# Loads around the output projection put in line, operand sums cut in quarters and moved, first w_up weight sums made by GpSimd

### What does this kernel compute?

```python
def mixer_block(u, ...):
    z = u @ w_in
    hq, hf, hi, hg, aq, ak, av, gates = jnp.split(z, SPLIT_POINTS, axis=-1)
    ...
    y_a = (rms_norm(o, hg_norm_w) * silu(hg)).reshape(B, T, HG_WIDTH)     # o: hgrn2_scan
    y_b = chunk_band_attention(aq, ak, av, rel_bias)
    gate_a, gate_b = jnp.split(jax.nn.sigmoid(gates), 2, axis=-1)
    merged = gate_a * (y_a @ w_branch_a) + gate_b * (y_b @ w_branch_b)
    return merged @ w_out

def reference(x, ...):
    h = x + mixer_block(rms_norm(x, norm_mix_w), ...)
    u = rms_norm(h, norm_mlp_w)
    h = h + jnp.square(jax.nn.relu(u @ w_up)) @ w_down
    return rms_norm(h, norm_final_w)
```

### What does the change do?

It puts the loads of w_out and of the first w_up pairs behind the landing of residual blocks; asks for the last w_up pair two places earlier; cuts the operand sums of the gates (t1 to t4) in quarters of one per attention step and moves some chains beside attention to other steps; puts the second norm ahead of the operand sums of the MLP and moves two of those four groups; and has GpSimd make the weight sums of w_up's first pair.

```diff
@@ -68,12 +68,12 @@
         row = qk
-        places = (0, 2, 3, 5, 6)
+        places = (0, 1, 3, 4, 6)
     for place, chain in zip(places, row):
...
-for q_ in range(4):
-    BESIDE[56 + 2 * q_] = ("g", 0, q_)
+for q_, place_ in enumerate((0, 3, 5, 6)):
+    BESIDE[56 + place_] = ("g", 0, q_)
@@ -215,6 +215,7 @@
         mp, ma, md = C("mp"), C("ma"), C("md")
+        mg = C("mg")
         fa, fd = C("fa"), C("fd")
@@ -446,19 +447,23 @@
                 pool.wait_ge(*gd.at("s4", 14))
...
+                pool.wait_ge(*hl[0].at())
                 pool.dma_start(out=WO[1], in_=w_out[1].rearrange("p (k c) -> p k c", c=512)).then_inc(wol[1].inc(), 16)
...
                 pool.wait_ge(*wol[1].at())
+                pool.wait_ge(*hl[1].at())
                 pool.dma_start(out=WO[2], in_=w_out[2].rearrange("p (k c) -> p k c", c=512)).then_inc(wol[2].inc(), 16)
...
                 pool.wait_ge(*wol[2].at())
+                pool.wait_ge(*hl[2].at())
                 pool.dma_start(out=WO[3], in_=w_out[3].rearrange("p (k c) -> p k c", c=512)).then_inc(wol[3].inc(), 16)
...
                         pool.wait_ge(*mp.at("p4", i - 3))
-                        pool.wait_ge(*md.at("s4", i - 3))
+                        pool.wait_ge(*(md.at("s4", i - 3) if i > 3 else mg.at("s4")))
                     pool.dma_start(out=WU[i % 3], in_=w_up[i].rearrange("p f (k c) -> p f k c", c=128)).then_inc(wul[i % 3].inc(i), 16)
@@ -468,19 +473,32 @@
                 pool.wait_ge(*op_.at("o", 0, 7))
+                pool.wait_ge(*hl[4].at())
                 load_up(0)
+                pool.wait_ge(*hl[5].at())
                 load_up(1)
...
                     load_down(n)
...
+                pool.wait_ge(*op_.at("o", 2, 7))
+                pool.wait_ge(*wul[0].at(0))
+                s1, s2, s3, s4 = SumM[0]
+                a11, a12, a21, a22 = WU[0][:, 0, 0:8, :], WU[0][:, 0, 8:16, :], WU[0][:, 1, 0:8, :], WU[0][:, 1, 8:16, :]
+                pool.tensor_tensor(out=s1, in0=a21, in1=a22, op=ALU.add).then_inc(mg.inc("s1"), 1)
+                pool.wait_ge(*mg.at("s1"))
+                pool.tensor_tensor(out=s2, in0=s1, in1=a11, op=ALU.subtract).then_inc(mg.inc("s2"), 1)
+                pool.tensor_tensor(out=s3, in0=a11, in1=a21, op=ALU.subtract).then_inc(mg.inc("s3"), 1)
+                pool.wait_ge(*mg.at("s2"))
+                pool.tensor_tensor(out=s4, in0=a12, in1=s2, op=ALU.subtract).then_inc(mg.inc("s4"), 1)
                 pool.wait_ge(*op_.at("T", 7))
...
                     for cg in range(4):
-                        if cg == 0 and 2 * fb + 3 < N_PAIR:
-                            load_up(2 * fb + 3)
-                        if cg == 2 and 2 * fb + 4 < N_PAIR:
-                            load_up(2 * fb + 4)
+                        if fb < 13 and cg in (0, 2):
+                            load_up(2 * fb + 3 + cg // 2)
+                        elif fb == 13 and cg < 3:
+                            load_up(29 + cg)
                         if fb < 14:
@@ -745,7 +763,7 @@
-                def product(P, Aa, Dd, name, i, w, ready, sums, T, first_read):
+                def product(P, Aa, Dd, name, i, w, ready, sums, T, first_read, made):
@@ -758,7 +776,7 @@
                     elif name == "p5":
-                        pe.wait_ge(*Dd.at("s1", i))
+                        pe.wait_ge(*made("s1", i))
                         pe.wait_ge(*Dd.at("t1"))
@@ -766,7 +784,7 @@
                     elif name == "p6":
-                        pe.wait_ge(*Dd.at("s2", i))
+                        pe.wait_ge(*made("s2", i))
                         pe.wait_ge(*Dd.at("t2"))
@@ -777,7 +795,7 @@
                     elif name == "p7":
-                        pe.wait_ge(*Dd.at("s3", i))
+                        pe.wait_ge(*made("s3", i))
                         pe.wait_ge(*Aa.at("c2", i))
@@ -785,7 +803,7 @@
                     else:
-                        pe.wait_ge(*Dd.at("s4", i))
+                        pe.wait_ge(*made("s4", i))
                         pe.wait_ge(*Dd.at("c22", i))
@@ -801,7 +819,7 @@
                             pe.wait_ge(*td.at("b", 63))
-                        product(gp, ga, gd, name, i, WG[(i + 1) % 3], wgl[(i + 1) % 3].at(i + 1), SumG[i % 2], TG_, free)
+                        product(gp, ga, gd, name, i, WG[(i + 1) % 3], wgl[(i + 1) % 3].at(i + 1), SumG[i % 2], TG_, free, gd.at)
                         continue
@@ -886,7 +904,8 @@
                         free = [od.at("o", *[x for x in OS if O_AT[x] % 6 == b][-1]) for b in range(5)]
-                        product(mp, ma, md, name, i, WU[i % 3], wul[i % 3].at(i), SumM[i % 2], TM_, free)
+                        product(mp, ma, md, name, i, WU[i % 3], wul[i % 3].at(i), SumM[i % 2], TM_, free,
+                                lambda name, i: md.at(name, i) if i else mg.at(name))
                     else:
@@ -1464,19 +1483,23 @@
-                    if s == 40:
-                        dve.wait_ge(*tp.at("o", 31))
-                        dve.wait_ge(*tp.at("v", 1, 11))
-                        dve.tensor_tensor(out=TG_[0], in0=b12, in1=b11, op=ALU.subtract).then_inc(gd.inc("t1"), 1)
-                    elif s == 43:
-                        dve.wait_ge(*gd.at("t1"))
-                        dve.tensor_tensor(out=TG_[1], in0=b22, in1=TG_[0], op=ALU.subtract).then_inc(gd.inc("t2"), 1)
-                    elif s == 58:
-                        dve.wait_ge(*tp.at("k", 7, 2))
-                        dve.tensor_tensor(out=TG_[2], in0=b22, in1=b12, op=ALU.subtract).then_inc(gd.inc("t3"), 1)
-                    elif s == 61:
-                        dve.wait_ge(*gd.at("t2"))
-                        dve.tensor_tensor(out=TG_[3], in0=b21, in1=TG_[1], op=ALU.subtract).then_inc(gd.inc("t4"), 1)
...
+                    if 40 <= s < 48 or s >= 56:
+                        t, part = (s - 40 if s < 48 else s - 48) // 4, s % 4
+                        k2 = slice(2 * part, 2 * part + 2)
+                        if s == 40:
+                            dve.wait_ge(*tp.at("o", 31))
+                            dve.wait_ge(*tp.at("v", 1, 11))
+                        elif s == 56:
+                            dve.wait_ge(*tp.at("k", 7, 2))
+                        if t == 1:
+                            dve.wait_ge(*gd.at("t1"))
+                        elif t == 3:
+                            dve.wait_ge(*gd.at("t2"))
+                        left, right = ((b12, b11), (b22, TG_[0]), (b22, b12), (b21, TG_[1]))[t]
+                        name = "t%d" % (t + 1)
+                        dve.tensor_tensor(out=TG_[t][:, k2, :], in0=left[:, k2, :], in1=right[:, k2, :],
+                                          op=ALU.subtract).then_inc(gd.inc(name) if part == 3 else gd.inc(name, part), 1)
@@ -1588,8 +1611,7 @@
                             norm_mid(7)
-                        if item[1] >= 4:
-                            row_sums(item[1] - 4)
+                            row_sums(1)
                         continue
@@ -1600,11 +1622,10 @@
                         norm_mid(tt - 1)
-                    if (cg, tt) == (2, 7):
...
-                        for name in ("s1", "s2", "s3", "s4"):
-                            up_sum(name, 0)
+                        if tt == 6:
+                            row_sums(0)
                 rows_in(7)
+                row_sums(2)
                 row_sums(3)
```

### What does the profiler show before the change?

How to read it: one execution, slowest core, us unless ns; L and a number is a source line. 1 busy time by engine, 2 the same in 40 slices (tenths; PEclk the granted TensorE clock), 3 DMA queues, 4 the chain that set the end, 5 groups by cost and what they waited for, 6 DMA issues and landing times.

```text
span 2046.4 us, 32845 instructions; the slowest of 8 cores (2035.6 to 2046.4 us)
## 1 busy us (share of the span) xinstructions
PE 1941.9 (95%) x11152; PEld 976.8 (48%) x11152; DVE 1038.0 (51%) x1779; ACT 695.6 (34%) x1222; POOL 95.6 (5%) x183
## 2 busy tenths in 40 slices
PE   5999999999999889999997989999999999999988
PEld 4894444445555444444443434444444444444433
DVE  3444676743334444444421555555555555555536
ACT  5554555623444442222210442222222222222233
POOL 2000000000000000000000000000000000000000
PEclk9999999999999899999998999999999999999999
DMA  9541323324112446554258322444444444444444
GB/s 224 146 107 32 51 43 62 63 42 86 29 30 49 70 78 102 90 91 73 53 107 175 89 42 54 82 83 83 83 83 83 83 83 83 83 83 83 83 93 165
DMA packets 32460, 169.92 MB, mean 83 GB/s; under 512 B 3888, under 2 KB 3888, under 8 KB 19760
## 3 DMA queue, kind: packets, MB, share of 16 engines
q0 software_dynamic: 24480, 146.81, 38.7%
q1 hardware_dynamic: 7824, 21.01, 2.9%
HBM read 289.44 MB, written 8.39 MB: 146 GB/s over the span
## 4 chain that ended last, share of the span: by engine, by line
PE 84%; DMA 5%; DVE 4%; issue 4%; ACT 3%; DVEq 0%; ACTq 0%; POOLq 0%; SPq 0%; POOL 0%
PE psum L792 27%; PE psum L877 21%; PE psum L536 8%; PE psum L556 7%; PE psum L823 5%; PE psum L518 5%; DMA arena<-xw 4%; PE psum L546 4%; PE psum L858 2%; DVE arena L1354 1%; PE psum L695 1%; PE psum L715 1%; DMA arena<-w_up 1%; PE psum L505 1%; PE psum L550 1%
## 5 line engine op out<-in xcount | busy, mean ns | idle before, releaser
L792 PE MATMUL psum<-arena 128*128 128x512 bf16 x2632 | 615.2, 381 | 14.0 <-DMA arena<-w_up 6.8
L877 PE MATMUL psum<-arena 128*128 128x512 bf16 x2048 | 474.2, 379 | 0.0
L1627 DVE TENSOR_TENSOR arena<-arena,psum 128x512 f32<-128x512 f32 x480 | 321.3, 685 | 209.3 <-PE psum L877 205.4
L792 PEld LDWEIGHTS psum<-arena 128*128 128x128 bf16 x2632 | 258.0, 98 | 328.1 <-issue 21.4
L877 PEld LDWEIGHTS psum<-arena 128*128 128x128 bf16 x2048 | 200.3, 98 | 241.9 <-issue 0.5
L536 PE MATMUL psum<-arena 128*128 128x512 bf16 x1024 | 230.6, 379 | 0.0
L556 PE MATMUL psum<-arena 128*128 128x512 bf16 x640 | 147.9, 386 | 14.5 <-ACT arena L1082 9.0
L536 PEld LDWEIGHTS psum<-arena 128*128 128x128 bf16 x1024 | 97.7, 98 | 111.1
L858 PE MATMUL psum<-arena 128*128 128x512 bf16 x512 | 115.3, 387 | 14.2 <-DVE arena L1598 14.2
L823 PE MATMUL psum<-arena 128*128 128x512 bf16 x512 | 120.6, 379 | 1.3 <-ACT arena L1092 1.3
L518 PE MATMUL psum<-arena 128*128 128x256 bf16 x1024 | 116.5, 275 | 2.6 <-ACT arena L919 1.4
(11 more groups left out here) (181 smaller groups left out, 1681.5 us busy)
## 6 DMA issues: line engine op xcount, KB each, us to landing
arena<-w_up POOLq DMA_DIRECT2D x32, 1024.0 KB, 10.7
arena<-w_down POOLq DMA_DIRECT2D x64, 512.0 KB, 6.1
arena<-xw POOLq DMA_DIRECT2D x16, 1024.0 KB, 10.0
arena<-w_gate POOLq DMA_DIRECT2D x16, 1024.0 KB, 10.1
arena<-w_rec POOLq DMA_DIRECT2D x8, 1536.0 KB, 13.2
arena<-w_qk POOLq DMA_DIRECT2D x8, 1024.0 KB, 10.4
arena<-w_br POOLq DMA_DIRECT2D x16, 512.0 KB, 7.6
arena<-w_out POOLq DMA_DIRECT2D x4, 2048.0 KB, 17.2
```

The source lines that it names most:

```text
L792: ins = pe.matmul(bank, lhsT=lhs[:, k, :], rhs=rhs[:, k, :], start=first and k == 0, stop=k == 7, skip_group_check=not first)
L877: ins = pe.matmul(B[5 + n % 3], lhsT=lhs, rhs=rhs, start=k == 0, stop=k == (7 if both else 3))
L1627: dve.tensor_tensor(out=hv, in0=hv, in1=B[5 + DOWN_AT[fb, tt, cg] % 3], op=ALU.add).then_inc(md.inc("d", fb, tt, cg), 1)
```

### How fast was the old version?

| | |
|---|---|
| device time, median of 3 | 2048.39 us (2047.62 to 2049.28) |
| profiled execution, own time / span | 2047.9 us / 2046.4 us (core 3) |
| spans of the eight cores | 2044.9, 2036.9, 2038.7, 2046.4, 2044.5, 2035.6, 2038.2, 2046.0 us |
| busy: PE, DVE, ACT, POOL | 95%, 51%, 34%, 5% of the span |
| mean granted clock of TensorE, core 3 | 0.988 |
| load of an xw block, issue to landing, shortest / median / longest | 5.5 / 11.6 / 29.2 us |
| load of w_out, the same | 16.2 / 17.2 / 23.0 us |
| whole operand sum of 128x4096, a quarter's size (128x1024) | 2.28 us, 0.69 us |
| issues of the last two loads of w_up | 1923.9 us, 1949.8 us |

### What was predicted before the run?

TensorE was taken to bound the kernel, busy 95% of the span. Projection about 20 us, last w_up pair 9 and attention 5 sum to 34: 2048.4 - 34 = 2014.4, called 2015 us, range 2008 to 2027.

### Faster or slower?

The edit saved 1.7% of the run time.

The changed kernel takes 2014.97 us (median), the kernel before, timed beside it, 2048.84 us. The ratio is 0.9834, with a 95% interval of 0.9815 to 0.9854: about 34 us faster. The profiled execution took 2013.98 us; its slowest core, core 2, has a span of 2012.4 us.

The account below looks back on a forecast made before the run.

Parts of the forecast that it names:

- The gap at the 225th matmul: Projection: with loads in line, third xw load lands near 1086 (wanted 1094); 14.2 us wait and 2.7 us slow pace go.
- The projection as a whole: Projection with the waits before p5: gap closed, norms ahead of sums, four sums on GpSimd; in all about 20 us.
- Norm ahead of sums: Before the projection's transposes: norms placed ahead of operand sums free about 5 us of TensorE's waits.
- the pile: Behind the last transpose: sums pile up, and GpSimd taking four off VectorE comes about even with that.
- Attention: Chains held by the copy of turned rows: 9.0 us wait, 2.4 us slow pace, mostly freed; 5 us net.
- the step without a chain: Attention, behind the turn: helps free the copy's waits, but that step itself grows, leaving 5 us net.
- the quarters: Attention: operand sums cut from 2.3 us wholes, with the chainless step, free most of the copy's waits.
- The last w_up pair: MLP: load asked for about 26 us earlier; 6.8 us wait and 2.4 us slow pace go, 9 us.

### Why the forecast held, and where some of its steps did not

The main cause, worth 12 of the 34 us: TensorE no longer waits for loads of rows of x (residual blocks) that are crowded by weight loads. With the five waits taken out that keep the w_out and first w_up loads behind them, and nothing else, the third residual block took 29.5 us again, a gap of 10 to 16 us came back on every core, and the kernel took 2027.4 us instead of 2015.0. Second comes attention: with its chains back in their old steps the kernel took 2024.3 us. Third is the last w_up load, which no longer comes late.

The forecast was 34 us: 20 from the projection with the stretch to p5, the first product that needs operand sums, 9 from the last w_up load and 5 from attention. Measured on the slowest cores were 14.7 (16.4 less 1.7 before p5), 9.3 and 10.3. The total came out because two errors of about 5 us cancelled, and that was luck.

*The gap at the 225th matmul.* Forecast: 14.2 us of wait and 2.7 us of slow pace behind it go, since w_out[1] and the third residual block then land in time. So it was: the first 23 chains run through, on all cores. The bandwidth is shared, so that a block took 5.0 to 7.0 us alone and 15 to 18 us when issued behind a w_out load. But one step of the working was wrong: it gave the second and third blocks 17.5 us each and so had the third land 42 us after the first was issued. It landed 26 to 31 us after. The second block is issued 0.4 us ahead of w_out[1], and it took 7.5 us at most on any core. That made the third block safer than forecast, and w_out[1], which took 21.2 us on the slowest core where about 18 were forecast, tighter: it landed at 1062.4 us and its first chain started at 1062.9. The Trainium skill's page "DMA: Bandwidth & Descriptors", under "Rules for kernel authors", says that queues of different engines run on the same DMA engines and interleave; the trace agrees, with residual blocks from SyncE's queue at 5.0 to 7.0 us alone and 15 to 18 us behind one w_out load from GpSimd's.

*The projection as a whole: the step that failed.* Forecast: about 20 us. On core 3, the slowest before, whose loads then came in time, it was that: projection and stretch to p5 took 153.3 us before and take 132.5, 20.8 us less. On core 2, now the slowest, they take 138.6; over all eight cores the mean fell by 16 us. The forecast followed the loads up to the third residual block and stopped there. The seventh has two w_up and four w_down loads beside it and takes 24.3 us, and on four cores, where it landed 93 to 96 us after the first block was issued and not 85 to 89, TensorE waits for what VectorE does behind it, 3.9 us on core 2, then runs slow for a while (8.25 us for 31 matmuls that took 7.07 elsewhere). With the w_down loads put behind that block, it took 14.2 to 16.1 us, TensorE did not wait for it on any core, all eight projections took 118.8 to 119.2 us, and the kernel 2011.1 us.

*Norm ahead of sums.* Forecast: about 5 us of waits before the transposes are freed, and sums pile up before p5, about even with what GpSimd takes away. The direction was right: the wait before p5 grew from 4.3 to 7.2 us or more, the waits for norms fell from 4.0 to 0.6. With the operand sums put back ahead of the norms, the two stretches took 6 us more on cores whose seventh block was in time. But GpSimd does not pay for the pile. Its four sums take 2.1 to 3.1 us each, and what VectorE does beside them takes 2.60 us for 0.69 and 2.67 for 1.29, 3.6 us in all. With the four sums on VectorE the two stretches took 131.4 us, 1.1 us less. The Trainium skill's page "SBUF — State Buffer", under "SBUF: two separate sides", says that the two engines share one pair of ports under an exclusive lock, held for a whole instruction. The trace agrees: with the operand sums first, each VectorE sum that began beside a GpSimd sum ended about 0.5 us after it; in the changed kernel an eviction with one operand in PSUM kept its 0.68 us beside GpSimd's second sum.

*Attention: the second step that failed, by size.* Forecast: 9.0 us of waits for the copy of the turned rows and 2.4 us of slow pace are mostly freed, and the step without a chain grows by as much as to leave 5 us. Measured 10.3. The forecast missed that a second chain ran slow (5.26 us instead of 3.61) and that a chain for the gates waited 1.6 us for the same copy. With these, 14.6 us stood there before, and 2.5 us of such waits are left on core 3. Since attention fell by 10.3 us, the growth of the step without a chain comes to about 2 us, an estimate from these figures; the forecast set some 6 us for it, by guess. It also gave the quarters a share. They have none here: with whole sums and the new steps attention took 266.1 us, with quarters and the old steps 272.9 to 274.8 us, and as changed 266.5 us. In the old steps a chain stood right behind the copy, and anything that held VectorE or ScalarE up was felt there; a step without a chain behind the turn takes that wait away, whatever the sums' size. Between the kernel before (274.3 to 276.8 us) and quarters in the old steps lie 1.8 us on average over the cores: the quarters help only where the wait still stands.

*The last w_up pair.* Forecast 9 us, 6.8 of wait and 2.4 of slow pace behind it; measured 9.3 on the slowest core, where the MLP stage fell from 756.7 to 747.4 us, with no wait for w_up left. On the other cores the stage fell by 5.8 to 9.3 us. This was read from the two traces and not tried by itself.

### What carries over to other kernels?

When a queue of small loads gates evictions, follow every one of its loads to the last, with what lands beside it: putting the first ones in line moved the crowd to a later one. A small load issued just ahead of a large one was hardly slowed; issued behind it, it took more than twice as long. Work handed from VectorE to GpSimd has to be priced with what it does to the VectorE operations that run meanwhile. One step between a copy and the chain that needs its bank was worth more (6 to 8 us) than cutting the work beside it in pieces (1.8 us on average, and nothing once the step was there).

### What did the runs show of the hardware?

A bf16 sum of 128x1024 took GpSimd 2.1 to 3.1 us and VectorE 0.69 us. Where both had such sums at once they went in turn, 2.3 to 2.6 us for each of VectorE's; operations of VectorE with a source in PSUM were not held.

TensorE fell to a slower pace behind short waits too, but not behind each of them. Kernel before, core 3, attention:

```profile
639.96 3.61 PE L556 MATMUL psum<-arena 128*128 128x512 bf16 x16 [1.43 <-ACT arena L1082]
...
704.16 5.26 PE L556 MATMUL psum<-arena 128*128 128x512 bf16 x16 [1.43 <-ACT arena L1082]
...
735.30 3.61 PE L550 MATMUL psum<-arena 128*128 128x512 bf16 x16 [1.58 <-ACT arena L1082]
```

The same wait of 1.43 us was followed by 16 matmuls at full pace in one block of steps and by 5.26 us for them in another, and a wait of 1.58 us by full pace, so the length of the last wait alone does not tell. With the longer waits gone, the granted clock from 655 to 680 us on core 3 went from 0.86 to 1.00.
